# Four logit banks for the late query tiles, two banks for projections, pooled chunks and modulation

**Profiler page.** How to read it: one execution, slowest core, us unless ns; L and a number is a source line. 1 busy time by engine, 2 the same in 40 slices (tenths; PEclk the granted TensorE clock), 3 DMA queues, 4 the chain that set the end, 5 groups by cost and what they waited for, 6 DMA issues and landing times.

```text
span 2306.8 us, 32471 instructions; the slowest of 8 cores (2300.3 to 2306.8 us)
## 1 busy us (share of the span) xinstructions
PE 2105.7 (91%) x10800; PEld 983.1 (43%) x10800; DVE 1048.3 (45%) x1457; ACT 1039.0 (45%) x1779; POOL 280.6 (12%) x267
## 2 busy tenths in 40 slices
PE   2878899999987999999998998899998799999994
PEld 1344444444433444444444444444443344444441
DVE  3355655555445830272026676555444672035103
ACT  1556777422246631262126788832225662133211
POOL 4001221211000011001130012211100001100100
PEclk9889999999999999999999999999999999999997
DMA  9459863733222777578751131073321367758771
GB/s 162 118 82 121 110 78 52 146 37 38 37 55 37 146 74 73 73 172 120 74 74 74 19 38 19 1 146 38 37 46 46 55 146 73 74 97 195 74 72 73
DMA packets 295358, 184.91 MB, mean 80 GB/s; under 512 B 219808, under 2 KB 287520, under 8 KB 291616
## 3 DMA queue, kind: packets, MB, share of 16 engines
q0 software_dynamic: 286432, 123.91, 45.6%
q1 hardware_dynamic: 8768, 58.93, 7.3%
HBM read 281.56 MB, written 25.17 MB: 133 GB/s over the span
## 4 chain that ended last, share of the span: by engine, by line
PE 82%; DVE 5%; DMA 4%; ACT 4%; issue 4%; POOL 0%; ACTq 0%; DVEq 0%; SPq 0%; POOLq 0%
PE ps L685 19%; PE ps L674 18%; PE ps L639 14%; PE ps L614 5%; PE ps L654 5%; PE ps L599 5%; PE ps L663 5%; PE ps L546 4%; PE ps L536 2%; PE ps L512 2%; DMA ring<-w_in 2%; ACT X L870 1%; ACT H L819 1%; PE ps L491 1%; DMA ring<-w_ff 1%
## 5 line engine op out<-in xcount | busy, mean ns | idle before, releaser
L674 PE MATMUL ps<-H,ring 128*128 128x512 bf16 x2048 | 453.2, 384 | 20.4 <-ACT H L819 20.1
L685 PE MATMUL ps<-M,ring 128*128 128x512 bf16 x2048 | 451.8, 379 | 0.0
L870 ACT ACTIVATE X<-ps,bias_sb 128x512 bf16<-128x512 f32 (+3 forms) x640 | 360.0, 630 | 61.2 <-PE ps L602 34.4
L639 PE MATMUL ps<-H,ring 128*128 128x512 bf16 x1536 | 362.8, 379 | 0.0
L674 PEld LDWEIGHTS ps<-H,ring 128*128 128x128 bf16 x2048 | 201.9, 99 | 269.2 <-issue 33.2
L685 PEld LDWEIGHTS ps<-M,ring 128*128 128x128 bf16 x2048 | 200.4, 98 | 241.6
L614 PE MATMUL ps<-X,M 128*128 128x512 bf16 (+3 forms) x640 | 224.5, 351 | 53.9 <-ACT X L870 53.2
L944 ACT ACTIVATE Y<-ps 128x512 f32<-128x512 f32 x192 | 114.6, 597 | 323.8 <-PE ps L639 323.7
L826 ACT ACTIVATE Y<-ps 128x512 f32<-128x512 f32 x112 | 66.7, 596 | 410.2 <-PE ps L685 372.3
L1312 DVE TENSOR_TENSOR M<-bias_sb 128x512 bf16<-128x512 f32 x128 | 88.4, 691 | 317.3 <-ACT bias_sb L965 317.1
L639 PEld LDWEIGHTS ps<-H,ring 128*128 128x128 bf16 x1536 | 150.2, 98 | 181.0
(11 more groups left out here) (133 smaller groups left out, 2152.1 us busy)
## 6 DMA issues: line engine op xcount, KB each, us to landing
ring<-w_ff POOLq DMA_DIRECT2D x64, 1024.0 KB, 10.2
ring<-w_in POOLq DMA_DIRECT2D x64, 256.0 KB, 5.8
X<-w_ada POOLq DMA_DIRECT2D x10, 1024.0 KB, 9.4
sqx<-w_ada POOLq DMA_DIRECT2D x10, 1024.0 KB, 10.1
xmix<-M SPq DMA_DIRECT2D x4, 2048.0 KB, 11.3
xff<-X SPq DMA_DIRECT2D x4, 2048.0 KB, 6.7
X<-xmix SPq DMA_DIRECT2D x4, 2048.0 KB, 12.9
outT<-X SPq DMA_DIRECT2D x4, 2048.0 KB, 8.0
```

The lines of the kernel that those rows point to most:

```text
L639: mm = e.matmul(out[:], lhsT=k8(s)[:, k, b * 128:(b + 1) * 128], rhs=H[:, t, k, :], start=k == 0, stop=k == KD - 1)
L674: mm = e.matmul(out[:], lhsT=k8(s)[:, k, cc * 128:(cc + 1) * 128], rhs=H[:, hf * 2 + tl, k, :], start=k == 0, stop=k == KD - 1)
L685: mm = e.matmul(out[:], lhsT=k32(s)[:, kc, :], rhs=aT(kc, tl), start=kc == 0, stop=kc == 31)
L870: e.activation(out=PT[:, n % 8, off:TT], in_=ps[n % 3][:, off:TT], func=AF.Exp, bias=bias_sb[:, g, h, j:j + 1], scale=0.125).then_inc(bank ...
```

**Starting point.**

- median of 3 timed runs: 2332.79 us (2310.91 to 2607.7)
- time of the profiled execution: 2308.3 us
- its span, slowest core: 2306.8 us
- TensorE busy: 2105.7 us (91%)
- VectorE busy: 1048.3 us (45%)
- ScalarE busy: 1039.0 us (45%)
- exponentials (L870): 640 instructions, 630 ns mean
- value matmuls (L614): 640, idle before them 53.9 us, of which 53.2 us for the exponential
- TensorE busy, 250 to 400 us: 136.7 of 150 us
- TensorE busy, 1350 to 1500 us: 133.0 of 150 us

**Computes.**

```python
z = h @ w_in                       # q, k, v, forget, pool, conv (3), gates
logits = einsum('bhqd,bhkd->bhqk', qb, kb) * scale + cum_f[q] - cum_f[k]   # 8 heads x 64, causal
o = einsum('bhqk,bhkd->bhqd', softmax(logits), vb)
pooled = (trailing_mean(u, w) - u) @ w_pool * pool_scale    # w = 2, 4, 8, 16
conv = b_gate * causal_conv3(c_gate * h_conv)
mod = silu(c) @ w_ada + b_ada      # shift, scale, gate of both halves of a layer
```

**Change tried.** For g of 2 and 3 the logits have four banks (0, 1, 2 and 7), and TensorE issues them three steps ahead of the values instead of two. The pooled matmul, and in these tiles the modulation, no longer use bank 7: they take banks 5 and 6 in turn with the projections, in the order of the queue. In tiles 0 and 1 nothing changes.

```diff
+S_BANKS = ((0, 1, 2), (0, 1, 2, 7))
...
-            def modulation(l, g):
+            def modulation(l, g, pick=None):
...
-                out, full = open_bank(("mod", l, g), 7)
+                out, full = pick(("mod", l, g)) if pick else open_bank(("mod", l, g), 7)
...
-            def pool_unit(l, c, t):
-                out, full = open_bank(("pool", l, c, t), 7)
+            def pool_unit(l, c, t, pick):
+                out, full = pick(("pool", l, c, t))
...
-                            yield from pool_unit(l, t, item[2])
+                            yield from pool_unit(l, t, item[2], pick)
                         else:
-                            yield from modulation(*MODS[t])
+                            yield from modulation(*MODS[t], pick if part == 2 else None)

             def logits(l, n):
                 g, h, j = STEPS[n]
-                out, full = open_bank(("s", l, n), n % 3)
+                of = S_BANKS[g >= 2]
+                out, full = open_bank(("s", l, n), of[n % len(of)])
...
-                logits(l, 0)
-                logits(l, 1)
+                ahead = 0
                 for n in range(len(STEPS)):
-                    if n + 2 < len(STEPS):
-                        logits(l, n + 2)
+                    while ahead < len(STEPS) and ahead <= n + len(S_BANKS[STEPS[ahead][0] >= 2]) - 1:
+                        logits(l, ahead)
+                        ahead += 1
                     for _ in range(quota[n]):
                         next(fill)
                     mix_values(l, n)
```

More of the change, by code:

```diff
@@ L869, in probabilities @@
                 e.wait_ge(*banks.filled(("s", l, n)))
-                e.activation(out=PT[:, n % 8, off:TT], in_=ps[n % 3][:, off:TT], func=AF.Exp,
+                e.activation(out=PT[:, n % 8, off:TT], in_=ps[banks.at(("s", l, n))][:, off:TT], func=AF.Exp,
                              bias=bias_sb[:, g, h, j:j + 1], scale=0.125).then_inc(banks.release(("s", l, n)), 1)
@@ L1021, in modulation @@
                 e.wait_ge(*banks.filled(key))
-                e.tensor_tensor(out=ml[:, g * 4:(g + 1) * 4], in0=ps[7][:, 0:4],
+                e.tensor_tensor(out=ml[:, g * 4:(g + 1) * 4], in0=ps[banks.at(key)][:, 0:4],
                                 in1=vl[:, V_BADA + g * 4:V_BADA + (g + 1) * 4], op=ALU.add).then_inc(
```

**After the run.** Slower: a run takes 1.6% more time than it did.

The changed kernel took 2350.95 us (median of 4) against 2321.85 us before. In some executions of most kernels here the cores of one or both dies ran at a lower mean granted clock; the medians include those executions, the ratios leave them out, and for the last experiment, where two of five executions were free of it, these two are given. The ratio is 1.0157, 95% interval 1.012 to 1.0193, so the change is 1.6% slower, some 36 us on 2311 us. The profiled execution took 2347.63 us.

What follows compares the result with a forecast made beforehand. It took TensorE as the nearly full engine in tiles 2 and 3; 42 us of bank waits less 13 us taken back gave +29, taken as 25, on 2311 us: 2336 us, 8 times in 10 between 2314 and 2356 us.

Steps and rivals of the forecast that it cites:

- The main cause: Tiles 2 and 3, unit boundaries: projection 0 inherits projection 3's bank, freed late by VectorE's gated product; 42 us lost.
- The size of these waits: TensorE waiting for the gated product: an estimated 3 us at each of 14 unit boundaries, 42 us.
- What is given back: During each standstill ScalarE clears the pooled read and three exponentials, taking back 0.9 us 14 times: 13 us.
- the sum: Tiles 2 and 3: 42 us lost at unit boundaries, 13 us taken back, +29 us; 25 us taken.
- the lag: TensorE's added delay in tiles 2 and 3: part may shift away, so 25 us taken instead of 29.
- The step that failed: Adding up tiles 2 and 3: +29 us from waits lost and taken back, with no term for TensorE's clock.
- The fourth logit bank: Logits one more step ahead in tiles 2 and 3: gains almost nothing of the 32 us of waits.
- the 32 us: Value matmuls waiting for the exponential in tiles 2 and 3: 14.1 us in layer 0, 17.9 us in layer 1.
- The rival named in the prediction: Tiles 2 and 3: longer lead absorbs most of the 32 us, bank seldom binds; about 2290 us, no separate chance given.

Runs made afterwards that it cites:

- the last experiment: Kernel before, three logit banks, with ScalarE's reads of projections 0 and 1 and the pooled result one step later: 2281.35 and 2281.37 us, against 2310.15 to 2311.25 us.

**Why the prediction was right in its mechanism and too small in its sum.**

The change made the kernel 1.6% slower, some 36 us. The main cause is that the first projection of a unit now waits for the gated product before it gets its bank: 14 such waits, 33.2 us in all. They and the slower matmuls behind them make up the loss.

- **The main cause was the one named.** It was said that the first projection of a unit would now wait for the bank of projection 3, which VectorE frees behind the whole convolution and often behind a 3.34 us reciprocal. The trace shows it: 14 such waits, 33.2 us in all, up to 4.6 us each, where 0.5 us had been. With the shared banks alone and three logit banks the kernel took 2349.19 us, as slow as the whole change; with the whole change but the pooled chunk taking no turn, so that projection 0 follows ScalarE's quick read, it took 2316.07 us, and 2312.62 us was the time before.
- **The size of these waits was over-estimated.** 3 us each, 42 us in all, was the estimate; 2.4 us each, 33.2 us, was measured. The long ones came as read off (4.57 us at the boundary where more than 4 was said, 2.96 us where 3.6 was); but where 1 to 2 us was said to be the least, three of the 14 took less than 0.5 us.
- **What is given back was over-estimated too.** It was said that the standstill would cover the 0.9 us wait behind each pooled read, 13 us; waits for the exponential fell by 9.1 us (32.0 to 22.9). The two errors nearly cancel: +24 us of waits against +29 us in the sum, of which 25 were taken on the ground that part of the lag might shift away. That the waits came out at these 25 is partly luck.
- **The step that failed: the sum had waits alone, and put TensorE's clock at nothing.** The two stretches became 35.7 us longer, not 24 to 25. Behind a standstill of 4.57 us, 512-column matmuls start 0.42 us apart instead of 0.22, the granted clock was 0.50 there, and over the stretches it is 0.96 and 0.97 where it was 1.00. Counted in the trace, 54 matmuls started some 0.2 us late in this way, 10.9 us in all, which is the difference between the 36 us measured and the 25 predicted. The kernel without these standstills has its clock at 1.00 again and loses nothing that its interval can show; no run changed the clock without changing the waits, so the share of 11 us rests on that count and on the rest that the waits leave. The Trainium skill, page "TensorE: Matmul & The Clock Gate", Part 1, gives 426.7 ns and 215.7 ns between starts of such matmuls at 1.2 and 2.4 GHz; the trace agrees (0.42 and 0.22 us).
- **The fourth logit bank is worth nothing that these runs can show, as said.** Without the pooled matmul on both sides, so that no projection has to wait long for the gated product, three banks took 2298.68 us and four took 2298.14 us; with the shared banks they took 2349.19 and 2350.95 us. The reason is ScalarE's order. It does exp(n), then the read of whatever the queue finished in step n, then exp(n+1). Being ahead, it waits for that matmul, and TensorE then has one step of work before it needs exp(n+1), however many logits lie ready. Without the pooled matmul, the fourth bank lengthened ScalarE's idle time before its reads of projections 0 and 1 in layer 1 from 15.7 to 21.8 us, and TensorE's waits for exponentials stayed at 11.7 us there: the longer lead turned into a longer wait of ScalarE. The Trainium skill, page "TensorE: Matmul & The Clock Gate", says under "Architectural detail" that ScalarE and VectorE take their queues strictly in order; the trace agrees: after 2.07 us of idle time before a pooled read, four exponentials followed it at once.
- **The same was tested the other way round.** With three banks and the old lead, and only these reads put one step later in ScalarE's order, waits for the exponential fell from 32.0 to 6.7 us and the time from 2310 to 2281 us. So the 32 us were there to be had, but by order and not by depth. Whether the fourth bank adds anything once the order is mended was not tried.
- **The rival named in the prediction,** that the lead would absorb most of the 32 us and give about 2290 us, did not come. None of the 9.1 us need be put down to the lead: with the shared banks and only three logit banks, TensorE's waits for exponentials were 23.1 us, against 22.9 us with four.

**What to carry to other kernels.**

Ask of a rotating set of banks not how many it has, but whose reader the next taker inherits: one more guest in a two-bank rotation moved the taker from a bank freed early to one freed behind a convolution and a reciprocal, and cost 36 us in 14 places. A deeper lead helps only an engine whose own order lets it use the lead; where the waiting engine idles before an in-order read, try moving the read first (29 us here). And when a change puts standstills of several us on a matmul engine, add the slower matmuls behind them to the sum (11 us on 33 here).

**What the runs showed of the hardware.**

That the standstills cost beyond their own length had not been expected. 45 waits of 0.3 to 1.0 us for the exponential, spread over tiles 2 and 3 of both layers before, left the granted clock at 1.00. With 14 standstills of 0.4 to 4.6 us among them it fell to 0.96 and 0.97 over 190 and 180 us, and the matmuls behind the 4.57 us one ran at half speed. Seven of the 14 went with a stretch at the lower level. Which ones is not a matter of their length alone: one of 2.2 us did, one of 3.1 us did not.
